# A two-block transformer layer on one core: the last residual square put ahead of its operand conversions, the first norm's squares entered one slot earlier, the attention values and the last two state space products one slot later

## The chip, the core and the metric

The kernel runs on one NeuronCore of a Trainium2 chip. The metric is the device time of one execution in microseconds (us), and the kernel before stands at the median of three runs. The core has five engines that run their own instruction queues in order and meet only at semaphores: TensorE (PE, matrix products and transposes; PEld is its weight load), VectorE (DVE), ScalarE (ACT), GpSimd (POOL) and SyncE (SP, which here issues the loads).

## The reference

A sequence of 256 tokens of width 2048 goes through two blocks. Cut to its lines:

```python
# first block
h = h + hybrid_mixer(rmsnorm(h, norm_mix))          # w_in, convolutions, state space (ssd), w_out
h = h + memory_cross_attention(rmsnorm(h, norm_xa), mem_n)   # w_q, w_k, w_v, w_o
h = h + swiglu(rmsnorm(h, norm_ffn))                # w_gate, w_up, w_down
x = rmsnorm(h, norm_final)
# second block
qkv = rmsnorm_2(x, attn_norm) @ w_qkv               # three kinds of attention, a, b and c
x = x + concat(diff(q_a,k_a,v_a), stick(q_b,k_b,v_b), band(q_c,k_c,v_c)) @ w_o
h = rmsnorm_2(x, ffn_norm)
x = x + (silu(conv(h @ w_gate)) * (h @ w_up)) @ w_down
return rmsnorm_2(x, final_norm)
```

`rmsnorm` needs the sum of squares over the 2048 features of each token before its scale is known. In the state space part, each of the 32 heads forms a decay-weighted score tile and multiplies it with its values (the "state space product").

## The kernel before, in words

All weights are float32 and every product is made from split operands: a high part rounded to the fast matmul type and a low residue. Weights arrive in 930 pieces of 128 by 1024 (SP, line 485, into four `raw` buffers). ACT rounds each into `whi` (`split`, line 885; five buffers), and DVE subtracts to get `wlo` (`split`, line 1328). Activations are split the same way: ACT writes the high half (line 1235), DVE the low half (`lo`, lines 1320 and 1322). For each 128 by 128 weight block PE makes one product of 512 columns with the high weight and one of 256 with the low one.

**The order of the work** is written out by hand. `GEMM` lists the output tiles of all products in order (stages `su`, `sc`, `sb`, `bc`, `dt`, `xs`, `z`, `wo1`, `wo2`, `wq`, ..., `xo`, `g0`, ..., `qa`, `va`, `ka`, `qb`, `vb`, ..., `vc`, `ao1`, `ao2`, `g1`, ...). Four weight blocks are one *slot*, and there are 1860 slots. Each engine has a loop over the slots and emits its instructions slot by slot; nothing but the order in its own queue and the semaphores ties an engine to a slot. Smaller work is a *task*: `tasks()` gives the slot where it starts, and on each engine a generator emits its part, with `idle(n)` to let n slots pass. `LAG` gives, by stage, how many slots after its last block a tile is taken out on ACT and POOL.

On ACT one slot does, in this order: the tasks' steps, the values that leave at this slot, on odd slots one weight split, then every other tile that leaves:

```python
side.step(t)
for stage, j in leave_at.get(t, ()):
    if stage in VALUES:
        leave(stage, j)
if t % 2:
    (split_first if t // 2 + NW < 8 else split)(t // 2 + NW)
```

A split waits for its `raw` piece and, through `sub_done`, for PE to be through with the `whi` buffer that it overwrites. A tile ends on an odd slot, and the split of that slot waits for the same `sub_done` count as the tile's evacuation.

**Norms.** After each residual tile j of the stages `wo2`, `xo`, `d02` and `ao2`, ACT writes two high halves of the next operand (line 1235) and squares the tile (line 892). POOL adds the squares up (`add`, line 1918), and after tile 7 the two halves of the sum (line 1921). PE then multiplies with ones, at five slots into the next stage, and waits for that sum (`sum_half`). The squares of the very first norm are the task `sqx`, on ACT one square each second slot, on POOL one add each second slot.

**Values.** `va` (two tiles), `vb` and `vc` (one each) of the second block's attention are evacuated by ACT with two instructions each (line 1180), straight at the tile's end. `vb` ends at slot 1203, `vc` at slot 1267. The transposes of the last head pair of the first attention kind are PE's line 672; they wait for DVE's line 1598.

**State space.** Task `ssd` i handles heads 2i and 2i+1, starts at slot 296 + 4i, and makes its products `SSD_PV` slots later on PE: 10 for even i and 6 for odd i, so a pair of tasks falls on one slot (362 for i = 14 and 15). They wait for DVE's score tiles (lines 1465 and 1468). DVE multiplies the result with the gate (line 1474) two slots after. `bank_table` assigns the four small PSUM banks by these slots.

Of the kernel before, what the change touches and what calls it, by code (L numbers as in the profile page):

```python
# [174 lines left out]

def tasks():

    out = [(3, "sqx", 0), (20, "norm", 0), (30, "cr", 0)]
    out += [(END[NUM["sb", j]] // 4, "sc", j) for j in range(8)]
    out += [(after("bc"), "cb", 0), (after("dt") + 1, "dt", 0)]  # L180
    out += [(END[NUM["xs", j]] // 4 + 3 * (j == 0), "xs", j) for j in range(8)]
    z = first_slot("z")
    out += [(z + 4 + 4 * i, "ssd", i) for i in range(16)]
    out += [(after("z") - 2 + 12 * g, "grp", g) for g in range(4)]
    out += [(first_slot("wo2") + 14, "msq", 0), (first_slot("wo2") + 32, "mnorm", 0), (first_slot("wv") - 6, "mcol", 0)]
    q = first_slot("wq")
    out += [(q + 5, "norm", 1), (q, "mem", 0)]
    out += [(first_slot("wv") + s, "xa", h) for h, s in enumerate((-5, -3, 3, 5))]
    f = first_slot("g0")
    out += [(f + 5, "norm", 2), (f, "const", 0)]  # L190
    a = first_slot("qa")
    out += [(a + 5, "norm", 3), (a + 8, "mid", 0), (a + 28, "norm", 4), (a + 32, "qa", 0), (a + 35, "rcol", 0)]
    v = first_slot("ka")
    out += [(v + 9 + 7 * h, "dfa", h) for h in range(8)]
    out += [(v + 20 + 7 * h, "dfb", h) for h in range(8)]
    out += [(v + s, "stk", i) for i, s in enumerate((72, 84, 96, 108))]
    out += [(v + s, "bnd", i) for i, s in enumerate((117, 127, 135, 143))]
    out += [(END[NUM["ao2", j]] // 4 + 2, "xt", j) for j in range(8)]
    out += [(first_slot("g1") + 5, "norm", 5)]
    out += [(BEGIN[NUM["g1", j]] // 4, "pace", j) for j in (8, 16)]  # L200
    return sorted(out, key=lambda t: t[0])
# [1 line left out]

LAG = {"bc": 5, "xs": 5, "z": 3, "g0": 1, "g1": 1, "wo2": 2, "xo": 2, "d02": 2, "ao2": 2, "d12": 2}
LO_LAG = 3

GATHER_LAG = {stage: 1 for stage in ("z", "wq", "g0", "g1", "qa", "ka", "qb", "kb", "qc", "kc", "ao1")}
# [19 lines left out]
XA_PV = (14, 13, 13, 11)  # L229


SSD_PV = (10, 6)


FIN_ACT = [(0, 256), (256, 1024)]
# [27 lines left out]
def bank_table():  # L263

    uses = []
    for at, kind, i in TASKS:
        for name, lo, hi, sem, per, nth in BANKS.get(kind, ()):
            if sem == "y_made":
                lo, hi, value = XA_PV[i], XA_PV[i] + 2, made("xo", i)
            else:  # L270
                value = per * i + nth
            if sem == "ssd_z":
                lo, hi = lo + SSD_PV[i % 2], hi + SSD_PV[i % 2]
            uses.append((at + lo, at + hi, kind, i, name, sem, value))
    uses.sort(key=lambda u: u[0])
    until, last, out = [-1, -1, 26, 26], [None, None, ("acc2", 1), ("acc2", 1)], {}
    for lo, hi, kind, i, name, sem, value in uses:
        free = [b for b in range(4) if until[b] < lo]
        assert free, (kind, i, name, lo)
        b = min(free, key=lambda x: until[x])  # L280
        out[kind, i, name] = (b, last[b])
        until[b], last[b] = hi, (sem, value)
    return out


BANK = bank_table()


# [41 lines left out]
def idle(n):  # L330
    for _ in range(n):
        yield
# [181 lines left out]
def tensor_program(e, c):  # L514
# [90 lines left out]
    def ssd(i):  # L605
        p.wait_ge("dt_v", 6)
        p.wait_ge("cr", 4)
        for n, h in enumerate((2 * i, 2 * i + 1)):
            bank = take("ssd", i, f"b{n}")
            p.then_inc(mm(bank[:, 0:384], c.SEL[:, h:h + 1].to_broadcast([P, P]), c.ACS, True, True), "ssd_dec")  # L610
        yield from idle(SSD_PV[i % 2])
        bank = take("ssd", i, "o")
        p.wait_ge("xs_copy", i // 2 + 1)
        for n, h in enumerate((2 * i, 2 * i + 1)):
            E = c.ssd_e[i % 3][n]
            o = bank[64 * n:64 * n + 64, 0:T]
            p.wait_ge("ssd_e", 2 * i + n + 1)
            mm(o, c.XS[:, 64 * h:64 * h + 64], E[:, 0:256], True, False)
            last = mm(o[:, 128:256], c.XS[:, 2048 + 64 * h:2048 + 64 * h + 64], E[:, 256:384], False, True)
        p.then_inc(last, "ssd_pv")  # L620
        yield
# [236 lines left out]
def scalar_program(e, c):  # L858
# [307 lines left out]
    def done(stage, j):  # L1166
        b, n = bank_of(stage, j)
        return f"acc{b}", n + 1
# [28 lines left out]
    def leave(stage, j):  # L1197

        if stage in ("bc", "xs"):
            i = j if stage == "bc" else 4 + j  # L1200
            q = c.bc_q[j % 2] if stage == "bc" else c.xs_q[j % 3]
            a.wait_ge("xbc_conv", i + 1)
            a.then_inc(silu(c.Z[:, j * 512:(j + 1) * 512] if stage == "bc" else q, q), "xbc_silu")
        elif stage == "z":
            z = c.Z[:, j * 512:(j + 1) * 512]
            a.wait_ge("z_made", j + 1)
            a.then_inc(silu(z, z), "z_silu")
        elif stage == "wv":
            a.wait_ge("mcol_ok", 1)
            values(c.VM, 512, c.mcol, stage, j)  # L1210
        elif stage in VALUES:
            a.wait_ge("rcol_ok", 1)
            if stage == "vc":
                a.wait_ge("dif_pv", 8)
            values(c.V[stage[1]], 1024 if stage == "va" else 512, c.ucol, stage, j)
        elif stage[0] == "g":
            f = int(stage[1])
            if f:
                a.wait_ge("ffn_conv", j + 1)
            else:  # L1220
                a.wait_ge("ffn_gate", j + 1)
            q = c.f_u[j % 2] if f else c.f_q[j % 2]
            a.then_inc(silu(q, q), "ffn_silu")
        elif stage[0] == "u":
            f, part = int(stage[1]), j // 8
            q = c.f_u[j % 2] if f else c.f_q[j % 2]
            a.wait_ge("ffn_up", 22 * f + j + 1)
            a.then_inc(e.activation(c.hi("Y", 2 * (j - 8 * part), 2), two(q), ACT.Copy), "y_hi")
        elif stage in NEXT or stage in NORM:
            a.wait_ge(*done(stage, j))  # L1230
            if stage in NEXT:
                version, gain = NEXT[stage]
                op = MADE[version][0]
                for k in (2 * j, 2 * j + 1):
                    a.then_inc(e.activation(c.hi(op, k), c.xt(k), ACT.Copy, scale=c.gain(gain, k)),
                               "h_hi" if op == "H" else "y_hi")
            if stage in NORM:
                if stage == "ao2" and j < 3:
                    a.wait_ge("y_made", made("ao", 15))
                square(NORM[stage], j, c.xt(2 * j, 2))  # L1240
        if stage == "d12" and j < 3:
            a.wait_ge(*done(stage, j))
            for t in range(2):
                final_square(j, t)
            load(LN_EXP)
        if stage == "wo1" and j == 7:
            a.wait_ge("ssd_z", 16)
            e.dma_start(c.XS, c.d["mem"]).then_inc(c.sems["mem"], 16)
# [54 lines left out]
def vector_program(e, c):  # L1303
# [146 lines left out]
    def ssd(i):  # L1450
        yield from idle(1)
        v.wait_ge("xbc_conv", 12)
        v.wait_ge("ssd_pv", i - 2) if i > 2 else None
        for n, h in enumerate((2 * i, 2 * i + 1)):
            E, bank = c.ssd_e[i % 3][n], c.bank("ssd", i, f"b{n}")
            v.wait_ge("ssd_dec", 2 * i + n + 1)
            own = c.acs[:, 3 * h:3 * h + 3].unsqueeze(2).to_broadcast([P, 3, P])
            v.then_inc(e.tensor_tensor(three(E), three(bank[:, 0:384]), own, ALU.min), "ssd_min")  # L1458
        yield from idle(2)
        for n, h in enumerate((2 * i, 2 * i + 1)):  # L1460
            E, g = c.ssd_e[i % 3][n], h // 8
            cb = c.CB[:, g * 384:(g + 1) * 384]
            v.wait_ge("cb_mask", g + 1)
            v.wait_ge("ssd_exp", 2 * i + n + 1)
            v.then_inc(e.tensor_tensor(E[:, 0:384], E[:, 0:384], cb, ALU.mult))  # L1465
            v.wait_ge(*v.at)
            diag = two(E)[:, :, 0:P]
            v.then_inc(e.scalar_tensor_tensor(diag, c.ident.unsqueeze(1).to_broadcast([P, 2, P]), c.col("d_skip", h), diag,  # L1468
                                              ALU.mult, ALU.add), "ssd_e")
        yield from idle(SSD_PV[i % 2] - 1)  # L1470
        z = c.Z[:, i * T:(i + 1) * T]
        v.wait_ge("ssd_pv", i + 1)
        v.wait_ge("z_silu", i // 2 + 1)
        v.then_inc(e.tensor_tensor(z, c.bank("ssd", i, "o")[:, 0:T], z, ALU.mult), "ssd_z")  # L1474
        yield
# [629 lines left out]
```

## Time and profile before

| what | value |
|---|---|
| median of 3 runs | 2708.31 us (2708.31, 2707.91, 2722.0) |
| profiled execution | 2708.85 us |
| its span, first to last instruction | 2706.7 us |
| PE busy in the span | 2692.7 us, 99% |
| DVE, ACT, POOL busy | 1947.8, 1303.1, 96.3 us |
| mean DMA rate | 185 GB/s |

The profile's times count from the first instruction. A row of a timeline gives start, duration, engine, line, operation, output and inputs with shapes and count, and in brackets the engine's idle time just ahead of it with what ended it. Matmuls overlap in the pipeline, so a duration is longer than the distance to the next start, and the distance of starts is the better measure of PE's pace.

### The profile page before, as it was taken

Reading aid. Unit: us, or ns where it says so; the run is one execution under the profiler, and the core shown is the slowest. Engines: PE = TensorE matmul, PEld = TensorE weight load, DVE = VectorE, ACT = ScalarE, POOL = GpSimd, SP = SyncE. Lnnn points to the kernel's source line nnn. Section 1 sums busy time; section 2 is a strip of 40 time slices with the busy share of each in tenths; the row PEclk is TensorE's granted clock in tenths of the full one; section 3 lists DMA queues with packets and bytes.
Section 4 is the critical chain, followed back from the end, with each engine's and each line's share of the span. In section 5 each row is a group of like instructions: output and inputs, shape, how many; then the busy total and the mean of one; then the engine's idle time right before and its main releaser. Section 6 shows DMA issues by size and latency. Waiting matters only on the chain.

```text
span 2706.7 us, 37301 instructions
## 1 busy us (share of the span) xinstructions
PE 2692.7 (99%) x15242; PEld 2328.0 (86%) x15242; DVE 1947.8 (72%) x2419; ACT 1303.1 (48%) x1664; POOL 96.3 (4%) x68
## 2 busy tenths in 40 slices
PE   9999999999999999999999999999999999999998
PEld 7888888888898888888888888888888888888887
DVE  8777888986868665666566776777787757775775
ACT  6444456755545443444344554645544433443444
POOL 2000000012101000000000120000000000000000
PEclk9999999999999999999999999999999999999999
DMA  7555555456556655555555655454555555565554
GB/s 249 188 187 186 176 168 178 148 179 215 183 171 201 208 191 191 188 190 191 189 186 188 197 187 176 148 170 152 176 187 192 189 194 179 187 204 193 178 193 158
DMA packets 140059, 501.48 MB, mean 185 GB/s; under 512 B 15457, under 2 KB 18801, under 8 KB 139633
## 3 DMA queue, kind: packets, MB, share of 16 engines
q1 hardware_dynamic: 136512, 491.15, 55.4%
q10 hardware_dynamic: 3376, 7.96, 0.9%
q8 instruction: 120, 1.97, 0.3%
q14 instruction: 51, 0.41, 0.0%
HBM read 496.93 MB, written 3.68 MB: 185 GB/s over the span
## 4 chain that ended last, share of the span: by engine, by line
PE 93%; DVE 3%; ACT 2%; POOL 1%; issue 1%; DMA 0%; SPq 0%; DVEq 0%; POOLq 0%; ACTq 0%
PE PS L518 93%; DVE wlo L1328 1%; ACT whi L885 1%; POOL AR L1918 0%; DMA raw<-in_w_in 0%; DVE AR L1687 0%; DVE AR L1458 0%; ACT AR L991 0%; ACT L870 0%; DVE AR L1465 0%; DVE H L1322 0%; DVE AR L1311 0%; DVE AR L1474 0%; ACT AR L870 0%; DVE AR L1468 0%
## 5 line engine op out<-in xcount | busy, mean ns | idle before, releaser
L518 PE MATMUL PS<-H,whi 128*128 128x512 f32 x5072 | 1779.7, 396 | 1.1 <-ACT whi L1264 0.8
L1328 DVE TENSOR_TENSOR wlo<-raw,whi 128x1024 fp32r<-128x1024 f32 x929 | 1134.8, 1239 | 597.5 <-ACT whi L885 596.1
L885 ACT ACTIVATE whi<-raw 128x1024 fp32r<-128x1024 f32 x929 | 973.6, 1057 | 953.3 <-PE PS L518 878.3
L518 PE MATMUL PS<-H,wlo 128*128 128x256 f32 x5072 | 1411.0, 278 | 0.8 <-DVE wlo L1328 0.6
L518 PEld LDWEIGHTS PS<-H,whi 128*128 128x128 f32 x5072 | 951.0, 187 | 225.5 <-issue 5.7
L518 PEld LDWEIGHTS PS<-H,wlo 128*128 128x128 f32 x5072 | 954.2, 188 | 4.4 <-issue 1.9
L518 PE MATMUL PS<-Y,whi 128*128 128x512 f32 (+1 forms) x1408 | 473.3, 386 | 0.9 <-DVE XG L1823 0.6
L518 PE MATMUL PS<-Y,wlo 128*128 128x256 f32 x1344 | 374.0, 278 | 0.0
L518 PEld LDWEIGHTS PS<-Y,whi 128*128 128x128 f32 x1408 | 259.9, 188 | 58.3 <-issue 1.7
L518 PEld LDWEIGHTS PS<-Y,wlo 128*128 128x128 f32 x1344 | 253.0, 188 | 0.3
L518 PE MATMUL PS<-whi,Y 128*128 128x512 f32 x704 | 216.7, 389 | 0.0
L1687 DVE TENSOR_REDUCE AR<-PS 128x512 f32<-128x1024 f32 x140 | 171.5, 1225 | 22.3 <-PE PS L518 10.7
L518 PEld LDWEIGHTS PS<-whi,Y 128*128 128x128 f32 x704 | 131.9, 188 | 27.4
L870 ACT ACTIVATE AR<-AR 128x512 f32<-128x512 f32 x64 | 40.5, 633 | 223.1 <-DVE AR L1338 150.2
L518 PE MATMUL PS<-wlo,Y 128*128 128x512 f32 x352 | 137.0, 389 | 0.0
L1311 DVE TENSOR_TENSOR AR<-AR 128x512 f32<-128x512 f32 x126 | 87.2, 692 | 35.1 <-ACT AR L870 32.3
L1918 POOL TENSOR_TENSOR AR<-AR 128x512 f32<-128x512 f32 x42 | 66.2, 1575 | 1271.6 <-ACT AR L892 1259.1
L518 PE MATMUL PS<-whi,H 128*128 128x512 f32 (+1 forms) x384 | 105.0, 361 | 0.0
L1338 DVE SCALAR_TENSOR_TENSOR AR<-AR 128x255 f32<-128x255 f32 (+2 forms) x192 | 92.8, 483 | 6.8
L518 PE MATMUL PS<-AR 128*128 128x256 f32 (+9 forms) x552 | 93.5, 352 | 2.5 <-DVE AR L1849 1.2
L518 PEld LDWEIGHTS PS<-AR 128*128 128x128 f32 (+3 forms) x552 | 60.5, 171 | 20.8 <-issue 10.1
L518 PEld LDWEIGHTS PS<-wlo,Y 128*128 128x128 f32 x352 | 66.1, 188 | 13.8
(200 smaller groups left out, 1096.0 us busy)
## 6 DMA issues: line engine op xcount, KB each, us to landing
raw<-in_ffn SPq DMA_DIRECT2D x528, 512.0 KB, 4.5
raw<-in_w_in SPq DMA_DIRECT2D x177, 512.0 KB, 4.6
raw<-in_w_qkv SPq DMA_DIRECT2D x96, 512.0 KB, 3.9
raw<-in_w_out SPq DMA_DIRECT2D x64, 512.0 KB, 4.4
raw<-in_w_o SPq DMA_DIRECT2D x40, 512.0 KB, 3.7
raw<-in_w_q SPq DMA_DIRECT2D x8, 512.0 KB, 3.7
raw<-in_w_k SPq DMA_DIRECT2D x8, 512.0 KB, 3.7
raw<-in_w_v SPq DMA_DIRECT2D x8, 512.0 KB, 4.1
```

The lines of the kernel that those rows point to most:

```text
L518: return e.matmul(out, l, r, start=start, stop=stop)
L870: return e.activation(dst, src, ACT.Silu)
L885: a.then_inc(e.activation(c.whi[:, s % NW, :], c.raw[:, s % NRAW, :], ACT.Copy), "whi")
L1311: return e.tensor_tensor(two(dst), two(src), both(r), ALU.mult)
L1328: v.then_inc(e.tensor_tensor(c.wlo[:, s % NW, :], c.raw[:, s % NRAW, :], c.whi[:, s % NW, :].bitcast(F32), ALU.subtract), "wlo")
L1338: v.then_inc(e.scalar_tensor_tensor(dst[:, sh:T], src[:, 0:T - sh], taps(width - 1 - sh), dst[:, sh:T], ALU.mult, ALU.add), name if sh == ...
L1687: v.then_inc(e.tensor_reduce(two(dst), c.acc[b].rearrange("p m (h t) -> p m t h", h=2), AX, ALU.add), f"acc{b}", turn + 1)
L1918: g.then_inc(e.tensor_tensor(c.SUM, c.SUM, c.SQ[i % 2], ALU.add), "sum_add")
```

## The change

Four edits. The squares' task `sqx` starts at slot 2 rather than 3. The stages `va`, `vb` and `vc` get a lag of 1 slot on ACT. The products of the state space tasks 14 and 15 come one slot later (offsets 11 and 7, so slot 363), and the gate's multiply on DVE with them. For the last tile (j = 7) of the four normed stages, ACT squares ahead of the two conversions, where it squared after them.

```diff
-    out = [(3, "sqx", 0), (20, "norm", 0), (30, "cr", 0)]
+    out = [(2, "sqx", 0), (20, "norm", 0), (30, "cr", 0)]
...
-LAG = {"bc": 5, "xs": 5, "z": 3, "g0": 1, "g1": 1, "wo2": 2, "xo": 2, "d02": 2, "ao2": 2, "d12": 2}
+LAG = {"va": 1, "vb": 1, "vc": 1, "bc": 5, "xs": 5, "z": 3, "g0": 1, "g1": 1, "wo2": 2, "xo": 2, "d02": 2, "ao2": 2, "d12": 2}
...
-SSD_PV = (10, 6)
+SSD_PV = (10, 6) * 7 + (11, 7)
...
-                lo, hi = lo + SSD_PV[i % 2], hi + SSD_PV[i % 2]
+                lo, hi = lo + SSD_PV[i], hi + SSD_PV[i]
...
-        yield from idle(SSD_PV[i % 2])
+        yield from idle(SSD_PV[i])
...
             a.wait_ge(*done(stage, j))
+            if stage in NORM and j == 7:
+                square(NORM[stage], j, c.xt(2 * j, 2))
             if stage in NEXT:
...
-            if stage in NORM:
+            if stage in NORM and j < 7:
...
-        yield from idle(SSD_PV[i % 2] - 1)
+        yield from idle(SSD_PV[i] - 1)
```

## Rows read from the trace of the kernel before

**Rows 1.** Busy time in stretches: us, then each engine's busy (count), PEclk, DMA share, GB/s.

```profile
0.00:41.00 41.00, 37.33 (x193) 30.89 (x194) 33.29 (x37) 28.85 (x43) 15.51 (x12) 1.00 0.81 289
...
439.00:552.00 113.00, 112.57 (x685) 95.47 (x684) 103.84 (x159) 82.02 (x124) 3.17 (x2) 1.00 0.47 152
...
793.00:833.00 40.00, 38.91 (x289) 36.53 (x288) 32.11 (x39) 25.30 (x42) 11.72 (x8) 1.00 0.52 167
...
1605.00:1975.00 370.00, 368.99 (x2073) 309.34 (x2072) 274.56 (x482) 200.04 (x353) 8.68 (x7) 1.00 0.51 166
```

**Rows 2.** Waits of PE over the whole span: us in total, times, longest us.

```profile
PE PS L672 <- DVE AR L1598: 0.9, 1, 0.9
PE PS L518 <- POOL AR L1921: 0.8, 2, 0.6
...
PE PS L518 <- DVE AR L1468: 0.4, 1, 0.4
```

**Rows 3.** Timeline of ACT at the start: weight splits and the first squares.

```profile
17.45 0.61 ACT L892 ACTIVATE AR<-XG 128x512 f32<-128x512 f32 x1
...
19.09 1.06 ACT L885 ACTIVATE whi<-raw 128x1024 fp32r<-128x1024 f32 x1 [0.23 <-DMA raw<-in_w_in]
20.06 0.62 ACT L892 ACTIVATE AR<-XG 128x512 f32<-128x512 f32 x1
```

**Rows 4.** Timeline of PE: state space products of tasks 8 and 9, then 14 and 15.

```profile
507.70 1.77 PE L518 MATMUL PS<-AR 128*64 128x256 f32 x16
509.41 0.50 PE L518 MATMUL PS<-H,whi 128*128 128x512 f32 x1
...
549.70 0.88 PE L518 MATMUL PS<-AR 128*64 128x256 f32 x8
550.94 1.76 PE L518 MATMUL PS<-AR 128*64 128x256 f32 x8 [0.37 <-DVE AR L1468]
552.63 0.50 PE L518 MATMUL PS<-Y,whi 128*128 128x512 f32 x1
```

**Rows 5.** Timeline of DVE: the last score tile of task 15.

```profile
551.30 0.48 DVE L1468 SCALAR_TENSOR_TENSOR AR<-AR 128x256 f32<-128x256 f32 x1
```

**Rows 6.** Timeline at the end of `vb`: ACT, DVE and PE.

```profile
1754.34 1.27 ACT L1180 ACTIVATE AR<-PS,AR 128x512 f32<-128x512 f32 x2 [0.27 <-PE PS L518]
1755.50 1.06 ACT L885 ACTIVATE whi<-raw 128x1024 fp32r<-128x1024 f32 x1
1756.59 1.23 DVE L1328 TENSOR_TENSOR wlo<-raw,whi 128x1024 fp32r<-128x1024 f32 x1 [3.28 <-ACT whi L885]
...
1758.63 0.28 PE L518 MATMUL PS<-H,wlo 128*128 128x256 f32 x1
1759.82 0.52 PE L672 MATMUL PS<-AR 128*128 128x128 f32 x3 [0.90 <-DVE AR L1598]
```

**Rows 7.** Timeline at the end of `vc` (ACT, then PE's products with these values).

```profile
1865.53 1.26 ACT L1180 ACTIVATE AR<-PS,AR 128x512 f32<-128x512 f32 x2 [0.36 <-PE PS L518]
...
1868.20 1.73 PE L518 MATMUL PS<-AR 128*64 128x256 f32 x16
```

**Rows 8.** Timeline from `xo` to `g0`: ACT, DVE, POOL and PE.

```profile
828.08 0.89 ACT L1235 ACTIVATE H<-XG,AR 128x256 fp32r<-128x256 f32 x2
828.88 0.62 ACT L892 ACTIVATE AR<-XG 128x512 f32<-128x512 f32 x1
829.57 1.49 POOL L1918 TENSOR_TENSOR AR<-AR 128x512 f32<-128x512 f32 x1 [1.63 <-ACT AR L892]
829.83 2.33 DVE L1328 TENSOR_TENSOR wlo<-raw,whi 128x1024 fp32r<-128x1024 f32 x1
831.15 1.60 POOL L1921 TENSOR_TENSOR AR<-AR 128x256 f32<-128x256 f32 x1
832.08 1.34 DVE L1322 SCALAR_TENSOR_TENSOR H<-XG,AR,H 128x256 fp32r<-128x256 f32 x2
```

**Rows 9.** Waits of ACT's weight split for its transfer, first weights: total, times, longest.

```profile
ACT whi L885 <- DMA raw<-in_w_in: 40.3, 23, 3.3
```

## The prediction, made before the changed kernel was run

> **What bounds the kernel now.** I read the busy time by stretches first, then PE's waits, then the timelines around each wait. In the page PE is busy for 99% of the span. The stretches [rows 1] say where the rest lies: PE lacks 3.67 us in the first 41 us, 0.43 us between 439 and 552, 1.09 us between 793 and 833, and 1.01 us between 1605 and 1975. The stretches between these have no idle PE at all, and the last one lacks only the tail behind the last product. PEclk is 1.00 in every row, so there is no clock to win back. PE is the bound, the middle of the kernel holds about 2.5 us of idle PE, and an edit that only moves work on other engines can win little more than that. That is 0.1% of the time, where about 0.5% is what a measurement of this kernel can tell from no change.
>
> The waits [rows 2] name what stands behind those gaps: 0.9 us for DVE at line 672, 0.8 us in two pieces for POOL's folded sum (0.6 and 0.2), and 0.4 us for DVE's score tile. Each of the four edits aims at one of them, so I cost them one by one. The sum is made against the profiled execution (2708.85 us), which stands 0.54 us above the median of 2708.31 us.
>
> **Edit 1, the first squares at slot 2: nothing.** On ACT a task's step comes ahead of the weight split of the same slot, and splits stand on odd slots only. The squares stand at slots 3, 5, ..., 17, each behind the split of the odd slot before it and ahead of its own: square, split, square, as the trace has it [rows 3]. Moved to slots 2, 4, ..., 16 each still follows the split before and precedes the next; no even slot up to 16 holds anything else on ACT, and the wait for the vectors at slot 8 is emitted ahead of the step in either case. POOL runs only this task then, with the same semaphore waits. PE and DVE have no part in `sqx`, and the bank table doesn't list it. So the four instruction streams are the same as before, and the stall for the first sum (the 0.6 us of [rows 2]) stays. No DMA is issued by any of the moved steps, here or below.
>
> **Edit 2, the values one slot on: about 0.9 us.** A tile ends on an odd slot, where ACT now evacuates the values and then splits. With the lag the split of that slot goes first, since both wait for the same count of `sub_done`, and the values follow on the next, even slot. At the end of `vb` the values start at 1754.34 and the split at 1755.50 [rows 6]; the split will start 1.16 us sooner. DVE was idle for 3.28 us for that split, so its subtraction (start 1756.59) and the head's scaling behind it move by the same 1.16 us, and line 672, which PE waits for, is ready at about 1758.66. PE had stood idle for 0.90 us before 1759.82, thus would have got there at about 1758.9: the wait goes. The two bounds are 0 (something else is just as late) and 1.19 us (the distance of the starts at 1758.63 and 1759.82). I take 0.9, the idle time itself. What gets later is the values, by about one split (1.06). Those of `vc` are needed first: they end at 1865.53 + 1.26 = 1866.79, would end near 1867.85, and PE asks for them at 1868.20 [rows 7]. That leaves 0.35 us, so it costs nothing if the split starts on time. The values of `va` and `vb` are read many slots later, and their accumulators are next written a whole tile later; those moves cost nothing under the same cover.
>
> **Edit 3, the last two state space products at slot 363: about 1.2 us.** Tasks 8 and 9 took 507.70 to 509.41, 1.71 us for 16 products; tasks 14 and 15 took 549.70 to 552.63, 2.93 us [rows 4]. The 1.22 us more are one wait of 0.37 us and slow steps inside, since PE arrives before DVE has made the tiles; the last one ends at 551.30 + 0.48 = 551.78 [rows 5]. One slot is about 2706.7 / 1860 = 1.46 us, so the products begin near 551.1, task 15's near 552.0, and all its tiles are there by 0.2 us. The bounds are 0.4 us (only the shown wait) and 1.22 us; I take 1.2, since the tiles' end lies ahead of both arrivals. Late next: the gate's multiply on DVE moves from slot 364 to 365, both between the same two splits, and its readers, the group squares of the fourth group, start at slot 390, 25 slots on. The bank table comes out the same: at slot 363 as at 362 the least recently used free banks are the same two, and the group sum's bank, taken up to 363, is not free in either case.
>
> **Edit 4, the last square first: about 0.3 us, at one place of four.** Of the four normed stages only `xo` makes PE wait for the sum: the waits show two pieces in all, and the larger is the first norm's [rows 2]. There the square starts at 828.88, behind two conversions that start at 828.08 [rows 8], and will start 0.80 us sooner. The folded sum then ends near 832.0 rather than at 831.15 + 1.60 = 832.75, and PE's wait of 0.2 to 0.4 us goes. The conversions end 0.5 us later, and their residues on DVE stand at 832.08 behind other work, so that they don't notice; PE reads them at the 29th block of the next tile, about 2 us after. In the other three places the square comes sooner for a sum that nobody waits for.
>
> This last price is the least sure, for POOL and DVE hinder each other here. POOL's half-length add (256 columns) took 1.60 us where the full-length one took 1.49, and DVE's subtraction took 2.33 us beside them [rows 8] where the one at 1756.59 took 1.23 [rows 6]. So which of them comes first matters: if the half-length add falls behind one more subtraction, it ends 1.23 us later than the 832.0 above, at 833.2, and the stall grows by 0.4 us where it should have gone. The Trainium skill (SBUF — State Buffer, Who interferes with whom) has a rule that speaks against the edit: a DVE instruction with two SBUF inputs and a GpSimd one that reads SBUF exclude each other, and whichever issues first keeps the shared ports for its whole length. By that rule alone the earlier add could take the ports ahead of DVE's work and the half-length add then lose its turn, which is the case just priced; by the rows' plain shift it gains. I take the shift, since in the rows the half-length add got its turn after one subtraction.
>
> **Sum.** 0 + 0.9 + 1.2 + 0.3 = 2.4 us. The profiled execution would go to 2706.45 us, its span to 2704.3, and the median to 2705.9 us. All engines are paced by PE through `sub_done`, so what PE wins in the middle shifts everything behind it and isn't given back at the end.
>
> **Rivals.**
> - A: DVE is late again one slot on, so that the state space products wait as long as before. For it: DVE is busy for 103.84 of 113 us there [rows 1]. Against it: the tiles end at 551.78 whatever PE does. It gives 0.9 + 0.3, so 2707.1 us.
> - B: the half-length add loses its turn, as above: 0.9 + 1.2 - 0.4 = 1.7, so 2706.6 us.
> - C, the slower side: the split that now stands ahead of the values of `vc` waits for its transfer, and PE waits for the values behind it. Early in the kernel such a wait went up to 3.3 us [rows 9]. It decides once the wait passes the 0.35 us of cover, and turns the whole change slower once it passes 2.4 + 0.35 = 2.75; at 3.3 PE would lose 2.95, and the kernel stands at 2708.9 us. Against it: at `vc` the split followed its values at once, with no wait for a transfer.
> - D: the changes don't do what they say. For edit 1 that is my forecast. If the earlier start did reach the sum of the first norm, its 0.6 us came on top: 2705.3 us. If none of the edits freed PE, the time stays at 2708.3 us.
>
> **Chances.** The forecast (2.0 to 2.8 us won) 0.60; A 0.13; B 0.09; the first norm also freed 0.03; nothing won 0.08; C 0.04; something that no row shows, 0.03. None of the named cases comes near 13.5 us, the 0.5%, so same has 0.98, and the last 0.02 are shared by faster and slower. The range starts at all upper bounds together (1.19 + 1.22 + 0.4, and 0.6 for the first norm: 3.4 us, 2704.9), with 0.4 us for the spread between the two closest runs before, thus 2704.5. It ends at the slower rival, 2708.9.
>
> **What would show it.** In the profile after: the wait at line 672 for line 1598 is gone, and the split at the end of `vb` starts ahead of the two values; the products of tasks 14 and 15 take 1.7 to 2.0 us in one piece; the wait for POOL's sum stands once, with 0.6 us, at the first norm; the stretch to 41 us is as it was. A new PE wait for line 1180 would show C, a wait of 0.6 us near 833 would show B, and a wait for line 1468 would show A. A change of the clock row, or a difference of over 13 us, would make the whole reckoning wrong.

## The result, and the profile after

| | before | after |
|---|---|---|
| median of 22 runs | 2708.31 us (2707.81 to 2722.0) | 2705.04 us (2704.62 to 2707.93) |
| ratio, 95% interval | | 0.9984 [0.9978, 0.9991] |
| profiled execution, its span | 2708.85, 2706.7 us | 2707.93, 2706.1 us |

The changed kernel is faster by 3.27 us, 0.12%, and the interval, which counts the one run of before at 2722.0 us, excludes no change. I had forecast 2705.9 us and called it a change that a measurement could hardly tell from none; the direction and most of the places were as written, the sizes were too small, and one effect of the change was not on my list at all. Of all runs of the kernel before, on several chips, some lie in a second group 14 us higher, near 2722 us, so medians are given for the lower group (under 2715 us) and the runs of the upper one are counted.

The profiled execution of the changed kernel is its longest run, 2.9 us above its median; what made it so follows the waits. First the busy time by stretches (the columns are those of [rows 1]):

```profile
0.00:41.00 41.00, 38.12 (x195) 31.57 (x196) 33.38 (x38) 29.25 (x44) 15.49 (x12) 1.00 0.81 290
439.00:552.00 113.00, 113.00 (x693) 96.17 (x691) 103.21 (x160) 82.37 (x124) 3.18 (x2) 1.00 0.47 154
552.00:793.00 241.00, 240.07 (x1418) 211.78 (x1419) 175.23 (x209) 127.77 (x182) 31.35 (x22) 1.00 0.58 191
793.00:833.00 40.00, 39.13 (x293) 37.02 (x293) 31.61 (x37) 25.74 (x42) 10.92 (x8) 1.00 0.52 170
1605.00:1975.00 370.00, 369.87 (x2078) 310.26 (x2077) 275.95 (x482) 200.17 (x354) 10.11 (x7) 1.00 0.51 167
```

Against [rows 1], the 0.43 us of idle PE between 439 and 552 are gone, and of the 1.01 us between 1605 and 1975 only 0.13 are left. The stretch from 552 to 793, which had no idle PE, now has 0.93 us. The waits of PE (us in total, times, longest) name it:

```profile
PE PS L518 <- DVE AR L1851: 1.2, 1, 1.2
PE PS L518 <- POOL AR L1952: 0.9, 1, 0.9
PE PS L518 <- DVE wlo L1330: 0.6, 1, 0.6
PE PS L518 <- DVE XG L1825: 0.6, 2, 0.3
PE PS L518 <- DVE H L1324: 0.5, 1, 0.5
```

Lines behind 1231 stand two further down than before. None of the three waits of [rows 2] is left: no wait at line 672, none for the score tile (now 1470), none for POOL's folded sum (now 1923). New is 0.9 us for another sum of POOL's (1952). It comes from a transfer, as ACT's timeline shows:

```profile
590.70 1.06 ACT L885 ACTIVATE whi<-raw 128x1024 fp32r<-128x1024 f32 x1 [5.36 <-DMA raw<-in_w_out]
```

ACT stood 5.36 us for one weight piece. In a second profile of the same kernel (`after_again`, below) the wait for this piece is 3.14 us:

```profile
588.34 1.06 ACT L885 ACTIVATE whi<-raw 128x1024 fp32r<-128x1024 f32 x1 [3.14 <-DMA raw<-in_w_out]
```

What follows on ACT and POOL stands 2.35 us sooner there, PE does not wait for line 1952, the span is 2703.4 us and the time 2705.16. So the 0.9 us belong to this one execution and not to the change. They are less than half of what it lost, as PE's timeline shows:

```profile
600.17 0.28 PE L518 MATMUL PS<-Y,wlo 128*128 128x256 f32 x1
601.38 0.67 PE L518 MATMUL PS<-AR 128*128 128x256 f32 x2 [0.93 <-POOL AR L1952]
...
679.62 0.59 PE L518 MATMUL PS<-AR 128*128 128x256 f32 x2
```

The product with that sum starts 1.21 us behind the one ahead of it, where `after_again` has 0.12: 1.09 us lost. From there to the next product with a sum PE makes a pair of products (512 and 256 columns) each 353 ns, where `after_again` makes one each 347 ns, and the stretch takes 78.24 us rather than 76.70: another 1.54 us, without any wait. The two make 2.63 of the 2.77 us between the two executions. These two paces come back below.

**The values and the split of `vb`**: ACT, DVE, then PE.

```profile
1754.87 1.06 ACT L885 ACTIVATE whi<-raw 128x1024 fp32r<-128x1024 f32 x1 [0.33 <-PE PS L518]
1755.84 1.25 ACT L1180 ACTIVATE AR<-PS,AR 128x512 f32<-128x512 f32 x2
1755.96 1.23 DVE L1330 TENSOR_TENSOR wlo<-raw,whi 128x1024 fp32r<-128x1024 f32 x1 [2.18 <-ACT whi L885]
...
1759.11 0.28 PE L518 MATMUL PS<-H,wlo 128*128 128x256 f32 x1
1759.23 0.49 PE L672 MATMUL PS<-AR 128*128 128x128 f32 x3
```

The order of the first two rows is turned round against [rows 6], DVE's idle time falls from 3.28 to 2.18 us, and the transposes follow the product ahead of them after 0.12 us, where they followed after 1.19. That is 1.07 us won, more than the 0.90 us of idle time that the wait showed.

**The state space products** of tasks 14 and 15 on PE, with the last score tile on DVE:

```profile
550.26 1.72 PE L518 MATMUL PS<-AR 128*64 128x256 f32 x16
550.58 0.48 DVE L1470 SCALAR_TENSOR_TENSOR AR<-AR 128x256 f32<-128x256 f32 x1
551.91 0.50 PE L518 MATMUL PS<-Y,whi 128*128 128x512 f32 x1
```

They take 1.65 us in one piece; [rows 4] had 2.93 in two. That is 1.28 us won. The last score tile ends at 551.06. PE makes the products of task 15's two heads side by side; those of the first start at 550.96, those of the second at 551.11, 0.05 us behind the tile's end, where the two heads of task 14 start 0.01 us apart. So the tile is not quite in time, though no wait shows. In the eight profiles with this slot the last head's products start 0.05 to 0.06 us behind the tile's end, and the sixteen take 1.54 to 1.65 us.

**From `xo` to `g0`**: ACT, POOL, DVE and PE.

```profile
828.91 0.62 ACT L892 ACTIVATE AR<-XG 128x512 f32<-128x512 f32 x1
829.43 0.90 ACT L1237 ACTIVATE H<-XG,AR 128x256 fp32r<-128x256 f32 x2
829.61 1.34 POOL L1920 TENSOR_TENSOR AR<-AR 128x512 f32<-128x512 f32 x1 [0.88 <-ACT AR L892]
829.73 1.26 DVE L1510 TENSOR_TENSOR AR<-AR 128x16 f32<-128x16 f32 x1
830.91 1.37 DVE L1324 SCALAR_TENSOR_TENSOR H<-XG,AR,H 128x256 fp32r<-128x256 f32 x2
831.03 0.96 POOL L1923 TENSOR_TENSOR AR<-AR 128x256 f32<-128x256 f32 x1
...
833.23 0.28 PE L518 MATMUL PS<-H,wlo 128*128 128x256 f32 x1
833.35 0.59 PE L518 MATMUL PS<-AR 128*128 128x256 f32 x2
```

The square stands ahead of the conversions, the half-length add comes straight behind the full one and ends at 831.99, 1.36 us ahead of PE's product. That product follows after 0.12 us; before, it followed after 0.52 us (832.28 to 832.80). That is 0.40 us won.

### The profile page after: what moved, and what is told of

The parts are those of the page before. It is cut to its first block, busy times and chain, and to the rows that moved or that the text cites. A ratio compares the mean times of both kernels' runs of the same rounds, so it can differ in the third digit from the quotient of the medians.

```text
span 2706.1 us, 37308 instructions
## 1 busy us (share of the span) xinstructions
PE 2693.5 (100%) x15242; PEld 2328.9 (86%) x15242; DVE 1948.4 (72%) x2419; ACT 1302.2 (48%) x1664; POOL 96.8 (4%) x68
## 4 chain that ended last, share of the span: by engine, by line
PE 99%; DVE 1%; ACT 0%; DMA 0%; POOL 0%; issue 0%; SPq 0%; DVEq 0%; ACTq 0%
PE PS L518 98%; DVE wlo L1330 0%; DMA raw<-in_w_in 0%; DVE H L1324 0%; PE PS L766 0%; PE PS L601 0%; ACT whi L885 0%; PE PS L743 0%; PE PS L672 0%; DVE XG L1825 0%; PE PS L642 0%; ACT AR L1299 0%; POOL AR L1950 0%; POOL AR L1952 0%; ACT AR L1180 0%
```

## The experiments

Each kernel of the table was timed 12 times in turn with the kernel before on the same chip; the ratio is over the runs of both groups, so its interval is wide where there are upper runs.

| kernel | chip | lower group: median (runs) | upper runs | before on that chip: lower median, upper of all | ratio over all runs [95%] |
|---|---|---|---|---|---|
| e1_squares_slot2 | 5 | 2708.42 (7) | 5 | 2708.24, 13 of 35 | 1.0003 [0.9981, 1.0025] |
| e2_values_lag | 5 | 2707.12 (9) | 3 | the same | 0.9992 [0.9972, 1.0013] |
| e3_ssd_slot363 | 5 | 2707.06 (6) | 6 | the same | 0.9998 [0.9976, 1.0021] |
| e4_square_first | 5 | 2707.64 (12) | 0 | the same | 0.9978 [0.9961, 0.9995] |
| after_again | 1 | 2705.10 (12) | 0 | 2708.18, 16 of 35 | 0.9969 [0.9952, 0.9986] |
| lean | 1 | 2705.01 (12) | 0 | the same | 0.9959 [0.9942, 0.9976] |
| norm0_one_on | 1 | 2704.87 (12) | 0 | the same | 0.9959 [0.9942, 0.9975] |
| vc_lag2 | 1 | 2706.89 (12) | 0 | the same | 0.9973 [0.9957, 0.999] |
| no_square | 0 | 2705.66 (12) | 0 | 2708.08, 1 of 17 | 0.9988 [0.9979, 0.9996] |
| no_square_again | 1 | 2705.77 (4) | 8 | 2708.02, 14 of 29 | 1.0002 [0.998, 1.0024] |
| xo_only | 1 | 2707.69 (12) | 0 | the same | 0.9969 [0.9952, 0.9986] |
| others_only | 1 | 2708.25 (5) | 7 | the same | 1.0007 [0.9985, 1.0029] |
| xo_product_on | 15 | 2707.61 (12) | 0 | 2708.10, 4 of 23 | 0.9992 [0.998, 1.0003] |
| xo_product_sooner | 15 | 2707.93 (4) | 8 | the same | 1.0021 [1.0001, 1.0042] |

### Each edit alone

The first edit alone:

```diff
-    out = [(3, "sqx", 0), (20, "norm", 0), (30, "cr", 0)]
+    out = [(2, "sqx", 0), (20, "norm", 0), (30, "cr", 0)]
```

> Edit 1 alone: the squares of the first norm entered at slot 2. Reading A (the instruction streams are unchanged): the time of the kernel before within 0.2 us, 2708.3. Reading B (the earlier entry frees the first norm's sum, whose 0.58 us wait is missing from the changed kernel's profile): 0.5 to 0.6 us faster, 2707.7. In A the sum's wait may still differ from profile to profile, since the first transfers land differently; in B it is gone in every one.

It moved nothing (+0.18 us in the lower group, with upper runs in the same share as before), and each engine's order of instructions is that of the kernel before. The wait for the first sum was 0.7 us in its profile.

The second edit alone:

```diff
-LAG = {"bc": 5, "xs": 5, "z": 3, "g0": 1, "g1": 1, "wo2": 2, "xo": 2, "d02": 2, "ao2": 2, "d12": 2}
+LAG = {"va": 1, "vb": 1, "vc": 1, "bc": 5, "xs": 5, "z": 3, "g0": 1, "g1": 1, "wo2": 2, "xo": 2, "d02": 2, "ao2": 2, "d12": 2}
```

> Edit 2 alone: va, vb and vc one slot later. Reading A (one stall behind vb, worth the 1.19 - 0.12 = 1.07 us by which the distance of starts shrank): 1.0 to 1.1 us faster, 2707.25. The prediction's term was 0.9. Reading B (the edits gain only together): under 0.5 us.

The lower group fell by 1.12 us.

The third edit alone:

```diff
-SSD_PV = (10, 6)
+SSD_PV = (10, 6) * 7 + (11, 7)
```

(with the index `i` in place of `i % 2` where it is read)

> Edit 3 alone: the products of the state space tasks 14 and 15 at slot 363. Reading A: 1.28 to 1.4 us faster (2.93 less 1.65 us for the 16 products, and up to 0.12 more around them), 2706.95. The prediction's term was 1.2. Reading B (DVE's lateness is only carried on and given back by the stages behind): under 0.6 us.

The lower group fell by 1.18 us, a little under reading A.

The fourth edit alone:

```diff
+            if stage in NORM and j == 7:
+                square(NORM[stage], j, c.xt(2 * j, 2))
...
-            if stage in NORM:
+            if stage in NORM and j < 7:
```

> Edit 4 alone: the last tile's square ahead of the conversions in all four normed stages. Reading A: 0.40 us faster (distance of starts ahead of the sum's product 0.52, less 0.12), 2707.9. The prediction's term was 0.3. Reading B (POOL's half-length add loses its turn at the shared port): 0.4 us slower, 2708.7. Reading C (squares ahead help in the other three stages too): over 0.8 us faster.

The lower group fell by 0.60 us, 0.20 more than the trace shows at `xo`; the runs below do not explain these 0.20. What I had not looked for stands in the next column: none of its 12 runs lay in the upper group, where the other three kernels had 3 to 6 of 12.

### The whole, what of it is needed, and two edits beyond it

`after_again` is the changed kernel itself.

> The changed kernel once more, for a profile without the 5.36 us wait for one weight transfer, and on one chip with the runs below. Reading A (the gain is the three middle stalls and nothing else): 2.7 to 2.9 us under the kernel before, the sum of the terms in the traces, 1.07 + 1.28 to 1.4 + 0.37. Reading B (something more is won when the edits stand together): 3.2 us or more.

It stands 3.08 us under the kernel before in the lower group, between the two readings.

`lean` keeps of the change what the trace showed to matter: the lag for `vb` alone, the state space slot, the early square at `xo` alone.

```diff
-LAG = {"bc": 5, "xs": 5, "z": 3, "g0": 1, "g1": 1, "wo2": 2, "xo": 2, "d02": 2, "ao2": 2, "d12": 2}
+LAG = {"vb": 1, "bc": 5, "xs": 5, "z": 3, "g0": 1, "g1": 1, "wo2": 2, "xo": 2, "d02": 2, "ao2": 2, "d12": 2}
...
-SSD_PV = (10, 6)
+SSD_PV = (10, 6) * 7 + (11, 7)
...
+            if stage == "xo" and j == 7:
+                square(NORM[stage], j, c.xt(2 * j, 2))
```

> Only what the reading says pays: the lag for vb alone, the two state space products, the early square for xo alone; the first squares at slot 3, va and vc without a lag, and the squares of the other three stages behind the conversions, as before. Reading A: the time of the whole change within 0.2 us. Reading B (the parts left out carry some of the gain): over 0.4 us slower than the whole change.

It stands 0.09 us from the whole: the first edit, the lags of `va` and `vc` and the early square at the other three stages carry nothing that these runs can tell.

`norm0_one_on` is the change and, on PE, the first norm's products one slot later:

```diff
     def norm(n):
+        if n == 0:
+            yield
```

> The whole change, and PE's product for the first norm's sum one slot later, which gives POOL's sum 1.4 us more. Reading A (the wait for that sum, 0.58 to 0.7 us, comes in some runs and not in others, as the first transfers land, and the change didn't touch it): no wait for line 1923 at the first norm, the median 0 to 0.4 us under the whole change. Reading B (the wait was still in every run): 0.6 us under it.

At 2704.87 us it is the lowest of all, but within 0.25 us of the change and of `lean`: no gain that can be told.

`vc_lag2` puts the values of `vc` one more slot on:

```diff
-LAG = {"va": 1, "vb": 1, "vc": 1, "bc": 5, "xs": 5, "z": 3, "g0": 1, "g1": 1, "wo2": 2, "xo": 2, "d02": 2, "ao2": 2, "d12": 2}
+LAG = {"va": 1, "vb": 1, "vc": 2, "bc": 5, "xs": 5, "z": 3, "g0": 1, "g1": 1, "wo2": 2, "xo": 2, "d02": 2, "ao2": 2, "d12": 2}
```

> The whole change with a lag of 2 slots for vc, to price the slower rival: ACT then makes the high half of the stick-breaking output ahead of the values (start 1867.74 in the changed profile), so the values would end near 1869.3, where PE wants them at 1867.60. Expected: a new wait of PE for line 1180 of 1.5 to 1.8 us, and the kernel that much slower than the whole change. If PE's wait for these values had more cover than that: no change.

It costs 1.79 us against the change, in one new wait of PE, here on PE's list of waits and then in the timeline:

```profile
PE PS L518 <- ACT AR L1180: 1.8, 1, 1.8
```

```profile
1865.07 0.42 ACT L1128 ACTIVATE Y<-AR 128x256 fp32r<-128x256 f32 x1 [1.69 <-DVE AR L1644]
1865.39 1.25 ACT L1180 ACTIVATE AR<-PS,AR 128x512 f32<-128x512 f32 x2
...
1866.78 1.73 PE L518 MATMUL PS<-AR 128*64 128x256 f32 x16 [1.78 <-ACT AR L1180]
```

This is the wait of PE that I had named as the sign of rival C, with its price, but by another cause: ACT first makes the high half of line 1128, for which it waits 1.69 us for DVE, and no split waited for a transfer. In the changed kernel the wait does not come:

```profile
1864.99 1.06 ACT L885 ACTIVATE whi<-raw 128x1024 fp32r<-128x1024 f32 x1 [0.42 <-PE PS L518]
...
1865.95 1.25 ACT L1180 ACTIVATE AR<-PS,AR 128x512 f32<-128x512 f32 x2
...
1867.60 1.73 PE L518 MATMUL PS<-AR 128*64 128x256 f32 x16
```

The values end at 1867.20, PE starts on them at 1867.60: a cover of 0.40 us is left, where I had reckoned 0.35.

### Where the upper group comes from

The next runs ask which part of the change keeps the runs out of the upper group. `no_square` and `no_square_again` are the change without the fourth edit, the same kernel on two chips:

```diff
-            if stage in NORM and j == 7:
-                square(NORM[stage], j, c.xt(2 * j, 2))
...
-            if stage in NORM and j < 7:
+            if stage in NORM:
```

> Edits 1 to 3 without the early square. So far the kernels with the early square at xo never took the step of 14 us that the kernel before and edits 1, 2 and 3 alone take in 14 of 36 executions. Reading A (the early square removes what sets that step off): this kernel takes it too, in 3 to 7 of 12 executions, near 2719.6, and its other executions lie at 2705.6, 2.4 to 2.6 us under the kernel before. Reading B (chance, or the edits together): none of 12 does.

`before_look1` to `before_look3` are single profiled executions of the kernel before, meant to catch one of the upper group.

> The kernel before, unchanged, for a profile of an execution with the step of 14 us (2722). If it is the clock: a stretch with PEclk under 1.00 and all else as before. If it is one wait: a row of PE of some 14 us with its releaser, and reading A places it between xo and g0, near 830 us.

> The kernel before once more, for the same profile: the step of 14 us comes in about 4 of 10 executions, so one of three looks should show it, and where PE loses it.

> The kernel before a third time, for the same profile: the step of 14 us comes in about 4 of 10 executions, so one of three looks should show it, and where PE loses it.

These settled nothing: on that chip the kernel before had 1 upper run in 17, so that 0 of 12 says little, and all three executions fell in the lower group (2708.48, 2708.14, 2708.28 us). The next ran on a chip where nearly half of the runs of before are upper ones. `xo_only` has the early square at `xo` alone and `others_only` at the other three stages, each on top of the kernel before. First `xo_only`:

```diff
+            if stage == "xo" and j == 7:
+                square(NORM[stage], j, c.xt(2 * j, 2))
...
-            if stage in NORM:
+            if stage in NORM and not (stage == "xo" and j == 7):
```

> Edit 4 at xo alone, on the kernel before. Reading A: the 0.35 us of the trace to the 0.6 us of the whole edit 4 alone, near 2707.6, and no execution with the step of 14 us even where the kernel before takes it often. Reading B (the step has nothing to do with this square): it takes the step as often as the kernel before on the same chip.

Then `others_only`:

```diff
+            if stage in ("wo2", "d02", "ao2") and j == 7:
+                square(NORM[stage], j, c.xt(2 * j, 2))
...
-            if stage in NORM:
+            if stage in NORM and not (stage in ("wo2", "d02", "ao2") and j == 7):
```

> Edit 4 without xo: the early square in wo2, d02 and ao2 alone. Reading A: the time of the kernel before within 0.2 us, and its step of 14 us as often as there. Reading B (these three carry the 0.25 us by which the whole edit 4 won more than its trace shows at xo): 0.2 to 0.3 us faster, 2708.0.

With them ran `no_square` once more, and one more profiled execution of the kernel before:

> Edits 1 to 3 without the early square once more, on another chip. Where the kernel before takes the step in 4 of 10 executions: reading A, this one takes it in 3 to 7 of 12, near 2719.7; reading B, in none. Its undisturbed executions: 2705.6.

> The kernel before, for a profile of an execution with the step of 14 us: one wait of PE of that length with its releaser, or a stretch with PEclk under 1.00. If this look hits none, the place of the step stays open.

It is the square at `xo`: 0 upper runs of 12 with it alone, 7 of 12 with the other three, 8 of 12 with all but the fourth edit. With `xo` alone the lower group fell by 0.33 us; the other three stages won nothing (+0.23 us). And `before_look4` (2722.44 us, span 2720.3) caught the upper group. Its list of waits on PE names no wait that explains 14 us: the longest is 1.2 us, for DVE's line 1849, and the kernel before has that one in the lower group as well. The stretch from 900 to 1500 us, in the first feed-forward, shows the difference (columns as in [rows 1]), first `before_look4`, then `after_again`:

```profile
900.00:1500.00 600.00, 600.00 (x3398) 520.30 (x3397) 372.60 (x356) 244.13 (x249) 0.00 (x0) 1.00 0.57 188
```

```profile
900.00:1500.00 600.00, 600.00 (x3464) 524.69 (x3463) 380.68 (x365) 249.65 (x255) 0.00 (x0) 1.00 0.59 191
```

PE is never idle in either, and the granted clock is 1.00 (the upper of its two levels, 2.4 GHz) in both, yet it gets through 3398 products rather than 3464, 1.9% fewer. Over the some 700 us of gate and up products that is 13 us. PE's timeline around the norm's product shows where the pace is taken up, first in `before_look4`, then in `after_again`:

```profile
825.64 0.40 PE L518 MATMUL PS<-H,whi 128*128 128x512 f32 x1
...
831.65 0.40 PE L518 MATMUL PS<-H,whi 128*128 128x512 f32 x1
831.88 0.28 PE L518 MATMUL PS<-H,wlo 128*128 128x256 f32 x1
832.23 0.70 PE L518 MATMUL PS<-AR 128*128 128x256 f32 x2
...
833.11 0.39 PE L518 MATMUL PS<-H,whi 128*128 128x512 f32 x1
...
835.94 0.40 PE L518 MATMUL PS<-H,whi 128*128 128x512 f32 x1
```

```profile
825.62 0.40 PE L518 MATMUL PS<-H,whi 128*128 128x512 f32 x1
...
830.21 0.40 PE L518 MATMUL PS<-H,whi 128*128 128x512 f32 x1
830.45 0.28 PE L518 MATMUL PS<-H,wlo 128*128 128x256 f32 x1
830.57 0.59 PE L518 MATMUL PS<-AR 128*128 128x256 f32 x2
...
831.35 0.40 PE L518 MATMUL PS<-H,whi 128*128 128x512 f32 x1
...
835.51 0.40 PE L518 MATMUL PS<-H,whi 128*128 128x512 f32 x1
```

Ahead of the norm's product both go at one pace: 17 pairs (512 and 256 columns) in 6.01 us and 13 in 4.59, 353 ns for a pair. Behind it `before_look4` goes on so (8 pairs in 2.83 us, 354 ns), while `after_again` takes 12 pairs in 4.16 us, 347 ns, and both keep their pace through the stage. What differs at the product is the pause: 0.35 us from the start ahead of it against 0.12. The same over 20 pairs on either side, by the starts in each trace:

| profile | distance ahead of the product | pace ahead | pace behind |
|---|---|---|---|
| before | 0.52 us | 346.6 ns | 346.6 ns |
| before_look1 | 0.35 | 352.9 | 346.9 |
| before_look4 | 0.34 | 353.6 | 353.4 |
| others_only | 0.37 | 352.9 | 353.4 |
| xo_only | 0.12 | 353.5 | 346.6 |
| after_again | 0.12 | 352.9 | 346.6 |

So the pace is taken up anew at this product. That left two theories: the pause leaves the pace to chance, or the early square itself decides it, through what ACT, POOL and DVE then do beside PE. Two kernels tell them apart. `xo_product_on` is the kernel before with the pause taken away and no early square: on PE it asks for the sum one slot later.

```diff
     def norm(n):
+        if n == 2:
+            yield
         bank = take("norm", n, "b")
```

> The kernel before, with one thing moved: PE's products with ones for the norm behind the cross attention come one slot later, so that POOL's folded sum is there before PE asks for it; the square keeps its place behind the conversions. Theory P (PE's pace through the first feed-forward is picked anew where PE resumes at that product, and a pause there leaves it to chance): the distance of starts ahead of the product falls from 0.34-0.52 us to 0.12, none of 12 runs lies in the group 14 us higher, and the median goes down by 0.2-0.4 us, to about 2707.8. Rival Q (the early square itself keeps the pace, through what ACT and DVE do beside PE): the pause goes, but a share of the runs near that of the kernel before on this chip still lies at 2720-2722.

`xo_product_sooner` is `xo_only` with the pause brought back: PE asks one slot sooner, while ACT's and DVE's parts of the norm idle one slot more and stay where they were.

```diff
-    out += [(f + 5, "norm", 2), (f, "const", 0)]
+    out += [(f + 4, "norm", 2), (f, "const", 0)]
...
-        yield from idle(2)
+        yield from idle(2 + (n == 2))
...
-        yield
+        yield from idle(1 + (n == 2))
```

> The early square at the stage behind the cross attention alone, and PE's products with ones for that norm one slot sooner (ACT's and DVE's parts of the norm stay where they were), so that PE waits for POOL's sum again. Theory P: the distance of starts ahead of the product is 0.3-0.6 us again, and runs in the group 14 us higher come back (3 to 8 of 12, if the chip shows them for the kernel before). Rival Q: the pause is back and costs 0.2-0.4 us, but none of 12 runs lies in the higher group.

The product's distance was as meant in both, here on PE in the first and then in the second:

```profile
832.91 0.28 PE L518 MATMUL PS<-H,wlo 128*128 128x256 f32 x1
833.03 0.59 PE L518 MATMUL PS<-AR 128*128 128x256 f32 x2
```

```profile
830.31 0.28 PE L518 MATMUL PS<-H,wlo 128*128 128x256 f32 x1
830.67 0.70 PE L518 MATMUL PS<-AR 128*128 128x256 f32 x2
```

Without the pause and without the early square: 0 upper runs of 12, and 0.49 us won in the lower group, somewhat over the 0.2 to 0.4 expected. With the early square and the pause: 8 of 12. The second decides it, since before had only 4 of 23 on that chip; by itself the first would not (with 4 in 23 the chance of none in 12 is about 0.1). Over all timed runs, kernels that pause at this product have 86 upper runs of 245 (before 49 of 161, seven sets of runs of variants 37 of 84), and the eight sets of runs without a pause have 0 of 106; whether a kernel pauses is read from the one profile of each set. The pause is what lets the upper group in, and the early square keeps it out because it removes the pause.

## Why the prediction was right and wrong

**Edit 1 at nothing**: right, by the order of the instructions and by `e1_squares_slot2` and `lean`. What I read into it was wrong: "the stall for the first sum stays" with 0.6 us. It is gone in both profiles of the changed kernel, and not by this edit. With the same instructions it was 0.58 us in the profile of before, 0.22 in `before_look2`, none in the three other profiles of before, and 0.74 in `e1_squares_slot2`; `no_square` and `vc_lag2`, which have this edit, show 0.26 and 0.25. I took one execution's wait for the kernel's.

**Edit 2 at 0.9 us**: the mechanism right, the size too small. The trace gives 1.07 us, the lower group 1.12. I had both values, 0.90 for the idle row and 1.19 for the distance of the starts, and chose the idle row. But an idle time counts only from the modelled end of the product ahead; the next product can start 0.12 us after that one's start, so the loss was 1.19 - 0.12.

**Edit 3 at 1.2 us**: right in its mechanism and near in size: 1.28 us in the trace, 1.18 in the lower group. The upper bound of 1.22 was passed by 0.06, since I took the 1.71 us of tasks 8 and 9 as the time without a wait and the products now take 1.65. Rival A fell. But my words that all tiles would be there by 0.2 us were wrong: PE reaches the last head ahead of its tile and starts 0.05 us behind the tile's end.

**Edit 4 at 0.3 us, at `xo` alone**: 0.40 us in the trace, my upper bound, for the same reason as in edit 2 (0.52 - 0.12). That only `xo` counts is shown by `others_only` (+0.23 us) and `lean`. Rival B fell: the half-length add got its turn, and took 0.96 us where it took 1.60 in [rows 8]. What had to stand back was DVE: the multiply of 16 columns that starts 0.12 us behind POOL's add took 1.26 us and ended 0.04 us behind it, and nobody waited for it. The same multiply took 0.16 us in the profile of before, where POOL's add started 0.62 us behind it (828.95 and 829.57). By the Trainium skill (SBUF — State Buffer, Who interferes with whom) whichever of the two engines issues first keeps the shared ports, and the trace agrees with that in these 1.26 us. What failed is my step from the rule to the case of rival B. POOL's half-length add started 0.12 us behind a DVE instruction and took 0.96 us, against 0.80 at its shortest in the profile of before. But the DVE row at 830.91 is two instructions, of 0.47 and 0.97 us, and 0.47 is what each of them takes when it stands alone: POOL was held by the rest of one short instruction, not by a subtraction of 1.23 us, and then held the second.

**Rivals C and D**: C's wait did not come. `vc_lag2` shows that PE's wait for these values was a real danger one slot away, at 1.8 us, but not by the transfer that C named. D's second half, that nothing is freed, fell with edits 2 to 4.

**The sum**: 2.4 us forecast. The three places give 1.07 + 1.28 + 0.40 = 2.75 in the trace; the medians say 3.27 in the result and 3.08 for `after_again`. The step that failed is the size of the terms: the idle row taken for the loss in edit 2 (0.9, measured 1.07) and edit 4 (0.3, measured 0.40), and for edit 3 a time without a wait that was too long (1.2, measured 1.28). The 3.27 us lie above the 2.0 to 2.8 to which I gave 0.60; that 2705.04 us lies inside the range is luck, by the 1.0 us of room left there for the first norm's wait and the spread of the runs. The 0.3 to 0.5 us between the sum of the three places and the medians are not settled. Two things vary by as much: the first norm's wait, by 0.7 us from profile to profile, and PE's pace for some 15 us behind the state space products. It was 347 ns in the profile of before and 353 in `before_look1` to `before_look3`, which is worth 0.3 us.

**The sentence on measurement**: I wrote that about 0.5% is what a measurement of this kernel can tell from no change and put 0.98 on no change by it. That step failed too: no row stood behind the 0.5%. With 22 runs of each the interval is 0.13% wide, and a change of 0.12 to 0.16% stood clear of it.

**Not foreseen**: that a pause of 0.2 to 0.4 us at one product can change the pace of the 700 us behind it. I had one run at 2722.0 in front of me and passed over it. The profiled execution of before, taken from the lower group, has no trace of it. For the median of the result it changes nothing (1 of 22 runs of before was an upper one). On chip 1, where 16 of 35 runs were, the change takes away 3.1 us and, of the mean, another 16/35 of 14 us, 6.4.

**The best version**: the change, `lean` and `norm0_one_on` stand at 2705.10, 2705.01 and 2704.87 us on one chip, which these runs cannot tell apart.

## What to carry to other kernels

Price a stall of a pipelined engine by the distance of the starts on either side less the usual distance, not by the idle time in its row. When one run of a few lies far off, look for it with more runs and a profile before the terms are summed: here, on the chip with 16 of 35 upper runs, it held more of the mean than all three stalls together. Take a wait near the start of a kernel from several profiles, since with the same instructions it was anything from 0 to 0.74 us.

## What the runs showed of the hardware

PE has two paces for the same pair of products at the same granted clock of 1.00, with no idle time: 347 and 353 ns. The pace was taken up at the norm's product and held for the rest of the stage: of the twelve profiles with a pause there two went on at 353 ns, of the eight without one none did, though seven of those came in at 353 ns. Two other places show the same paces. In the profile of `after`, a pause of 1.21 us at 601.38 was followed by 353 ns up to the next product with a sum, 78 us on, which came without a pause and behind which PE went on at 347 ns. Behind the last state space products PE went at 353 ns, up to the next product with a sum some 15 us on, in ten of twelve profiles with a wait for the score tile and in six of eight without one: there an idle time of PE is not needed for the slower pace. Both profiles that went on at 353 ns behind the norm's product had also come in at 353 ns, and the four that paused and came in at 347 ns went on at 347; these are too few to tell whether that matters. Why a pause lets the slower pace in at the norm's product, and what in the engine holds a pace, stays open. The share of upper runs also differed from chip to chip for the same kernel: 1 in 17 to 16 in 35.
